# A weight stream through two rings: raw and low parts 6 to 5 pieces, high parts 4 to 5

**Profile.** The page is one execution under the profiler, slowest core; times in us unless marked ns, Lnnn a source line. Parts: engine busy times, 40 slices in busy tenths (PEclk is TensorE's granted clock), DMA queues, the critical chain, the costliest instruction groups (busy, mean ns, idle before and its releaser), DMA issues.

```text
span 863.3 us, 11959 instructions; the slowest of 8 cores (849.2 to 863.3 us)
## 1 busy us (share of the span) xinstructions
PE 749.1 (87%) x3316; PEld 552.6 (64%) x3316; DVE 715.3 (83%) x823; ACT 638.4 (74%) x807; POOL 0.2 (0%) x4
## 2 busy tenths in 40 slices
PE   3699999999899999999999868778787788777776
PEld 2467687887688878877778655556555455444443
DVE  4888788799997688997779899899888788888685
ACT  3866778879896698987677676667777667766665
POOL 0000000000000000000000000000000000000000
PEclk9999999999999999999999999979999999999999
DMA  8999999999999899999999999999999999999995
GB/s 246 315 318 299 339 329 335 339 309 310 321 292 321 273 316 342 340 300 299 293 308 336 342 343 337 330 310 328 339 348 345 324 335 347 343 320 342 341 299 174
DMA packets 41823, 274.67 MB, mean 318 GB/s; under 512 B 4640, under 2 KB 5024, under 8 KB 9888
## 3 DMA queue, kind: packets, MB, share of 16 engines
q1 hardware_dynamic: 41760, 273.92, 96.2%
HBM read 273.64 MB, written 0.26 MB: 317 GB/s over the span
## 4 chain that ended last, share of the span: by engine, by line
PE 47%; DMA 33%; DVE 9%; ACT 5%; issue 4%; SPq 1%; DVEq 0%; ACTq 0%
DMA raw<-in_w 33%; PE bank L1019 12%; PE bank L1020 11%; DVE wlo L645 7%; PE bank L985 6%; PE bank L987 5%; PE bank L986 5%; ACT whi L411 4%; PE bank L1040 3%; DVE parts L682 1%; PE bank L1125 1%; PE bank L1105 1%; PE bank L1106 1%; PE bank L992 1%; SPq L383 0%
## 5 line engine op out<-in xcount | busy, mean ns | idle before, releaser
L645 DVE TENSOR_TENSOR wlo<-raw,whi 128x1024 fp32r<-128x1024 f32 x498 | 583.7, 1220 | 95.8 <-ACT whi L411 91.5
L411 ACT ACTIVATE whi<-raw 128x1024 fp32r<-128x1024 f32 x498 | 498.6, 1053 | 175.4 <-DMA raw<-in_w 173.0
L1019 PE MATMUL bank<-whi,h_parts 128*128 128x512 f32 x256 | 112.4, 439 | 39.8 <-DVE wlo L645 39.5
L1019 PE MATMUL bank<-whi,own_parts 128*128 128x512 f32 x288 | 117.4, 408 | 3.3 <-DVE wlo L645 3.3
L1020 PE MATMUL bank<-wlo,own_parts 128*128 128x512 f32 x288 | 114.1, 396 | 0.0
L985 PE MATMUL bank<-whi,parts 128*128 128x512 f32 x256 | 101.3, 396 | 6.0 <-DVE wlo L645 4.4
L1020 PE MATMUL bank<-wlo,h_parts 128*128 128x512 f32 x256 | 103.7, 405 | 0.0
L1019 PEld LDWEIGHTS bank<-whi,h_parts 128*128 128x128 f32 x256 | 49.9, 195 | 83.0 <-issue 75.6
L987 PE MATMUL bank<-wlo,parts 128*128 128x512 f32 x256 | 99.9, 390 | 0.0
L986 PE MATMUL bank<-whi,parts 128*128 128x512 f32 x256 | 99.8, 390 | 0.0
L1019 PE MATMUL bank<-whi,parts 128*128 128x512 f32 x128 | 56.2, 439 | 26.7 <-DVE wlo L645 21.4
(11 more groups left out here) (166 smaller groups left out, 682.5 us busy)
## 6 DMA issues: line engine op xcount, KB each, us to landing
raw<-in_w SPq DMA_DIRECT2D x249, 1024.0 KB, 11.5
raw<-in_w SPq DMA_DIRECT2D x28, 256.0 KB, 13.3
ctx_raw<-in_mem_t SPq DMA_DIRECT2D x4, 512.0 KB, 10.6
ctx_raw<-in_x_t SPq DMA_DIRECT2D x4, 512.0 KB, 8.3
own_raw<-in_own_t SPq DMA_DIRECT2D x1, 528.0 KB, 5.5
late<-in_late SPq DMA_DIRECT2D x1, 256.0 KB, 11.5
out<-out_sb SPq DMA_DIRECT2D x2, 128.0 KB, 7.0
col<-in_col SPq DMA_DIRECT2D x1, 203.0 KB, 2.5
```

The lines of the kernel that those rows point to most:

```text
L411: act.activation(whi[:, n % HI_RING, s], raw[:, n % RING, s], ACT.Copy).then_inc(hi_ready, 1)
L645: dve.tensor_tensor(lo[:, s], src[:, s], hi[:, s].bitcast(F32), ALU.subtract).then_inc(lo_ready, 1)
L1019: pe.matmul(acc(b, 0), lhs, hi[:, kk, :], start=first, stop=False)
```

**Starting point.**

| what | before |
|---|---|
| median of 3 runs | 864.64 us (861.95 to 866.0) |
| the profiled execution | 864.81 us, span of its slowest core 863.3 us |
| TensorE matmuls busy | 749.1 us (87%) |
| VectorE busy | 715.3 us (83%) |
| ScalarE busy | 638.4 us (74%) |
| weight queue's share of the 16 DMA engines | 96.2%, 273.92 MB |
| mean rate | 318 GB/s |
| a raw piece, issue to landing, median | 11.5 us |

**Computes.**

```python
h = _rms(x, norm1_g)
proj = h @ w_in                              # conv, q, k, v, forget gate, memory q, gates
o_conv = (conv_bg * _causal_dwconv(conv_cg * conv_v, conv_w)) @ w_conv_out
o_fox = _forgetting_attention(fq, fk, fv, log_f) @ w_fox_out
o_mem = _memory_attention(mq, mem, ...) @ w_mem_out
merged = g[:, :, 0] * o_conv + g[:, :, 1] * o_fox + g[:, :, 2] * o_mem
x = x + merged @ w_out
x = x + jnp.square(jax.nn.relu(_rms(x, norm2_g) @ w_up)) @ w_down
```

**Patch.** The ring of raw and low parts has 5 slots, and that of high parts 5. Both hold 8 KB a partition and slot, so the memory is the same. The third and later loads of the context, and the sums that follow them, come one slot earlier, as `CTX_AT` has `RING` in it.

```diff
-RING, HI_RING, STAGES = 6, 4, 3
+RING, HI_RING, STAGES = 5, 5, 3
```

**Estimate beforehand.** The weight stream was taken to bound the late stretch and TensorE the middle. Late 0 us and middle about 4 us, added to 864.6, gave 868 us, range 860 to 880.

**Effect.** The kernel now needs 1.8% more time.

The changed kernel takes 879.48 us (median of 4 runs, 878.59 to 881.27), the kernel before 865.32 us beside it (864.64 without one run of 916.09); the ratio is 1.0179, with an interval of 1.0143 to 1.0216. The predicted 868 us was 4 us above the kernel before; 14 to 15 us were measured.

The account below looks back on a forecast made before the run.

Parts of the forecast that it names:

- the fifth high slot: High parts' ring: one more slot buys almost nothing, as ScalarE's high parts waited 1.8 us for TensorE, 173.0 us for transfers.
- The late stretch: 600 to 750 us, DMA share 1.00: five pieces leave 10.2 us for the transfer, engines should not run dry, 0 us.
- TensorE running short in the first half: In the middle, among pieces of 24 and 8 matmuls, one piece less of stock starves TensorE now and then.
- within 0.5%: Whole kernel: time changes by no more than 0.5% either way, chance 0.44.
- slower: Whole kernel: time rises by more than 0.5%, chance 0.42.
- the term for the middle: Middle of the kernel: 0.1 us for each of 32 heavy pieces plus nearly 1 us around the norms, about 4 us.
- disturbances: Around the norms, one piece less of stock costs nearly 1 us in all.
- The strongest way to the other side: Earlier context work and deeper high-part stock cut a tenth of 77.1 us of matmul waits for low parts, giving 857 us.

**Why the prediction was wrong in size.**

**The main cause: one raw slot less.** The prediction put the change at 4 us (868 against 864.6); 14 to 15 us were measured (879.48 us, ratio 1.0179). Cutting the ring of raw pieces from six slots to five with the high parts left at four took 888.99 us, 1.0256 times the kernel before (1.0216 to 1.0296). Five slots with five high slots against six with four also cost 14.4 us with the heavy pieces (the 32 pieces of keys and values, with 24 matmuls each where most have 8) cut to 8 matmuls (860.01 against 845.64 us) and 22.4 us with the context's loads on a queue of their own (884.77 against 862.38 us). Neither the fifth high slot nor the earlier context work is needed for it: with the context back at its old slots the kernel took 892.15 us.

**How it acts.** Where the chain of split, matmuls and evacuation is held up, a slot comes free late, and with five slots the transfers then pause more often. On the mean of eight cores the weight queue stood without packets for 38.8 us before and 61.2 us after, and for 59.5 to 60.8 us in four more runs with five raw slots (four high slots twice, the old context slots, the changed kernel again); of the 22 us, 8 came back as shorter packet times and 14 stayed in the span. The next hold-up can follow from the pause, as pieces arrive late: on the slowest core TensorE was busy for 5.16 of 8 us from 92 to 100 us, behind a piece that landed late (before: 8.00), and from 100 to 108 us the DMA share was 0.69 (before: 1.00). The pauses are shown, and so is that the slot count decides over the time. That the lead of the transfers (how long before its use a piece is asked for) is the link rests on the pauses: with each piece loaded as two halves, each asked for as soon as its half of the slot is free, they fell to 35.8 us, against 59.9 us of the changed kernel beside it. But the packets took 43 us longer in all and the kernel was slower as a whole (923.91 us), so the time itself is no proof.

**What held.** The late stretch, bound by the transfers, was put down for 0 us, as ten of the fifteen us of a turn of the ring would be left for a transfer: the share stayed at 1.00 with 338 GB/s (before 340), and from the first sum of squares ahead of the MLP to the end it took 297.0 us (before 299.3). The way in which a loss would come, TensorE running short in the first half, was right too. For the fifth high slot almost nothing was forecast; side by side, with five raw slots, the cores at a clock of 0.965 or more took 883 us on the mean with five high slots and 882 us with four. That 879.48 us still lies inside the range of 860 to 880 us is owed to the width of the range: the sum was 11 us short, and "within 0.5%" was held a little likelier (0.44) than "slower" (0.42).

**The step that failed: the size of the term for the middle.** It was put at about 4 us, 0.1 us for each of the 32 heavy pieces and nearly 1 us for disturbances. Measured on the slowest cores: 10.6 us behind at the last context sums (258.3 against 247.7 us), 13.8 us at the last key block, 16.0 us at the first sum of squares ahead of the MLP (5.7, 9.5 and 12.7 us on the mean of eight cores). Two readings lay under it. First, from 330 to 450 us TensorE at 120.00 of 120 us with a DMA share of 0.95 was taken for an engine that sets the pace, with a stream that has room. A full TensorE does not show how near the stock is to its end: with five slots it is still at 119.41 of 120 us there, with a share of 0.89. On the slowest core more of the loss had been made earlier, where its busy time fell by 2.3, 3.1 and 1.1 us in three stretches from 60 to 330 us (85.97 to 83.66, 97.29 to 94.18, 80.00 to 78.89). Second, the loss was hung on the heavy pieces. The pair of kernels with these pieces cut to 8 matmuls lost as much (14.4 us), so the other hold-ups suffice, which had been given 1 us in all. The heavy pieces have a part in the pauses, as five slots added 22 us of them in the full kernel and 12 us in this pair.

**The strongest way to the other side**, a tenth of the matmuls' 77.1 us of waits for low parts saved by earlier context work and a deeper stock of high parts, did not come: these waits rose to 82.7 us. Of the context's sums only the first half came earlier at all, by one slot.

Left open: how the loss divides among the single hold-ups (context, norms, attention), why the same change cost 14 to 15 us at first and about 20 us when it was timed again, and how much the earlier context work takes off with five slots (892.15 against 879.48 us, not timed side by side).

**What to carry to other kernels.**

The depth of a ring is judged by its longest hold-ups, not by its mean. Steadily, five pieces cost nothing here (share 1.00 late in the program); the first two thirds, full of irregular work, lost 16 us on the slowest core. When two rings share memory, do not take the slot from the one whose release starts a transfer for one that nobody waits for (here 1.8 us of waits for high parts); whether a seventh raw slot would gain anything was not tried. A ring of finer pieces is not the same as a ring of more pieces: loads by halves cut the pauses by 24 us and lengthened the packet times by 43.

**What the runs showed of the hardware beyond what was expected.**

A hold-up can be followed by a lower TensorE clock. On the slowest core of the changed kernel, first TensorE idles, then the granted clock falls:

```profile
228.00:236.00 8.00, 5.39 (x20) 3.69 (x18) 7.86 (x13) 7.74 (x12) 0.00 (x0) 0.83 0.71 180
236.00:244.00 8.00, 8.00 (x27) 6.85 (x27) 7.75 (x10) 3.23 (x4) 0.00 (x0) 0.53 0.84 310
```

From 236 to 244 us the granted clock is 0.53, near the lower of its two levels (1.2 of 2.4 GHz), with TensorE busy throughout on 27 matmuls; in the next 8 us it is 1.00 again, with 41. It is no mark of the five slots: core 7 of the kernel before shows the same.

```profile
220.00:228.00 8.00, 5.26 (x16) 3.51 (x17) 7.86 (x12) 8.00 (x13) 0.00 (x0) 0.88 0.93 302
228.00:236.00 8.00, 8.00 (x28) 7.01 (x27) 8.00 (x10) 4.17 (x5) 0.00 (x0) 0.50 0.93 370
```

Nor does it always come: core 3 of the changed kernel has TensorE busy for 5.29 of 8 us from 228 to 236 us and keeps a clock of 1.00. Over 150 to 250 us the mean clock of the two slowest cores is 0.95 after and 0.98 before, an estimated 3 us of work at full clock (0.03 x 100 us); over all eight cores it is 0.98 in both kernels, so the clock is no part of the loss as a whole.

And the same bytes in rows of 4 KB a partition instead of 8 moved more slowly with the DMA engines as busy: 309 to 328 GB/s on the eight cores from 600 to 750 us (mean 318, shares of 0.96 to 1.00), against 328 to 339 (mean 333, shares of 0.97 to 1.00) of the changed kernel beside it. Both had some cores at a lower TensorE clock in these runs.
